# A reordered first stage, and roots taken on ScalarE and VectorE instead of GpSimd

### What does this kernel compute?

```python
mod = silu(c) @ w_ada + b_ada                       # shift, scale, gate
h = rmsnorm(x, norm_gain) * (1 + scale) + shift     # x / sqrt(mean(x*x) + 1e-6)
a, ga, u, v, gb, ma, mb = split(h @ w_in)           # 512 x 5, then 1024 x 2
ya = pool_mixer(a) * silu(ga)                       # trailing means over 2, 4, 8, 16 rows, then a linear map
yb = spatial_gate(gelu(u), layernorm(gelu(v))) * silu(gb)     # triangular product over chunks of 128 rows
merged = sigmoid(ma) * (ya @ w_branch_a) + sigmoid(mb) * (yb @ w_branch_b)
x = x + gate * (merged @ w_out)
y = rmsnorm(x, final_gain)
```

### What was edited?

Five things change.

1. `order`, first stage: the second warm step goes; a(3) of block 1's first half moves behind T(1,1) and E(1,1); the second halves a(0) and a(1) move ahead of X 12, and a(2), T2 and E2 ahead of X 13; a(3) stands behind the pair of tiles 12 and 13.
2. The roots of x's rows: ScalarE takes a square root with 1e-6 as its bias, and VectorE a reciprocal in place; GpSimd's addition and power go. VectorE's xn waits for the root of the pair at the pair's last tile's count.
3. GpSimd's shift weights wait for the root of tile 7, which it no longer computes itself.
4. The last output tile takes the same order as the others: its first half goes ahead of finishing the tile before it.
5. The stores of y count on one semaphore, and SyncE's 17 waits at the end become one for 16 x 17.

```diff
-    order += [("warm", 8, 1), ("T", 1, 0), ("E", 1, 0)] + pair(6) + [("W", "shift0"), ("W", "shift1"), ("W", "v")]
-    order += [("a", g, 1, 0) for g in range(4)] + [("T", 1, 1), ("E", 1, 1)]
-    order += [("X", 8), ("X", 9)] + pair(8) + [("X", 10), ("X", 11)] + pair(10)
-    order += [("a", 0, 1, 1), ("X", 12), ("X", 13)] + pair(12) + [("a", 1, 1, 1), ("X", 14), ("X", 15)]
-    order += [("a", 2, 1, 1), ("T", 2), ("E", 2), ("a", 3, 1, 1)]
+    order += [("T", 1, 0), ("E", 1, 0)] + pair(6) + [("W", "shift0"), ("W", "shift1"), ("W", "v")]
+    order += [("a", g, 1, 0) for g in range(3)] + [("T", 1, 1), ("E", 1, 1), ("a", 3, 1, 0)]
+    order += [("X", 8), ("X", 9)] + pair(8) + [("X", 10), ("X", 11)] + pair(10) + [("a", 0, 1, 1), ("a", 1, 1, 1)]
+    order += [("X", 12), ("a", 2, 1, 1), ("T", 2), ("E", 2), ("X", 13)] + pair(12) + [("a", 3, 1, 1), ("X", 14), ("X", 15)]
...
-        if t == outs[-1]:
-            order += before + [("out", t, 0), ("out", t, 1)]
-        else:
-            order += [("out", t, 0)] + before + [("out", t, 1)]
+        order += [("out", t, 0)] + before + [("out", t, 1)]
...
+            elif stage == "root":                                   # ScalarE
+                t0, t1 = at_
+                P = rows[t0]
+                act.wait_ge(s("eps_t"), at("eps_t", 0))
+                act.wait_ge(s("xx"), at("xx", t1 - 1))
+                e.activation(rr[0:P, t0:t1], ss[0:P, t0:t1], AF.Sqrt, bias=eps_t[0:P, :]).then_inc(s("x_sqrt"), up("x_sqrt", t1 - 1))
...
+            elif stage == "root":                                   # VectorE
+                t0, t1 = at_
+                P = rows[t0]
+                dve.wait_ge(s("x_sqrt"), at("x_sqrt", t1 - 1))
+                e.reciprocal(rr[0:P, t0:t1], rr[0:P, t0:t1]).then_inc(s("rr"), up("rr", t1 - 1))
...
-                dve.wait_ge(s("rr"), at("rr", t))
+                dve.wait_ge(s("rr"), at("rr", t if t % 2 or t < 4 or t == SAMPLE else t + 1))
...
+                if name == "shift0":
+                    pool.wait_ge(s("rr"), at("rr", 7))
...
-            elif stage == "root":                                   # GpSimd
-                t0, t1 = at_
-                pool.wait_ge(s("xx"), at("xx", t1 - 1))
-                root(rr[0:rows[t0], t0:t1], ss[0:rows[t0], t0:t1], rows[t0], "rr", list(range(t0, t1)))
...
-                    e.dma_start(out=out, in_=x_out[t][0:rows[t], :]).then_inc(s(f"d_y{t}"), up(f"d_y{t}", 0, 16))
-        for t in [SAMPLE] + outs:
-            sp.wait_ge(s(f"d_y{t}"), 16)
+                    e.dma_start(out=out, in_=x_out[t][0:rows[t], :]).then_inc(s("d_y"), up("d_y", t, 16))
+        sp.wait_ge(s("d_y"), 16 * 17)
```

More of the change, by code:

```diff
@@ L1096, in sp_program @@
                 sp.wait_ge(s("y_s"), at("y_s", 0))
-                e.dma_start(out=ys, in_=x_out[SAMPLE][:, :]).then_inc(s(f"d_y{SAMPLE}"), up(f"d_y{SAMPLE}", 0, 16))
+                e.dma_start(out=ys, in_=x_out[SAMPLE][:, :]).then_inc(s("d_y"), up("d_y", SAMPLE, 16))
             elif stage == "out" and at_ == [8, 0]:
@@ L1106, in sp_program @@
                     sp.wait_ge(s("y_left"), at("y_left", t))
-                    e.dma_start(out=out[:, 0:512], in_=x_out[t][:, 0:512]).then_inc(s(f"d_y{t}"), up(f"d_y{t}", 0, 16))
+                    e.dma_start(out=out[:, 0:512], in_=x_out[t][:, 0:512]).then_inc(s("d_y"), up("d_y", t, 16))
                 else:
                     sp.wait_ge(s("y"), at("y", t))
-                    e.dma_start(out=out, in_=x_out[t][0:rows[t], :]).then_inc(s(f"d_y{t}"), up(f"d_y{t}", 0, 16))
-        for t in [SAMPLE] + outs:
-            sp.wait_ge(s(f"d_y{t}"), 16)
+                    e.dma_start(out=out, in_=x_out[t][0:rows[t], :]).then_inc(s("d_y"), up("d_y", t, 16))
+        sp.wait_ge(s("d_y"), 16 * 17)
         sp.wait_ge(s("d_y_right"), 16)
```

### What does the profiler show before the change?

How to read it: one execution, slowest core, us unless ns; L and a number is a source line. 1 busy time by engine, 2 the same in 40 slices (tenths; PEclk the granted TensorE clock), 3 DMA queues, 4 the chain that set the end, 5 groups by cost and what they waited for, 6 DMA issues and landing times.

```text
span 438.4 us, 7415 instructions; the slowest of 8 cores (435.3 to 438.4 us)
## 1 busy us (share of the span) xinstructions
PE 404.5 (92%) x2434; PEld 220.1 (50%) x2448; DVE 235.4 (54%) x410; ACT 182.2 (42%) x323; POOL 108.3 (25%) x147
## 2 busy tenths in 40 slices
PE   0269799999999999999999999999999999999993
PEld 0234555445555565555555555554545555444441
DVE  0242664567799576942322323223227567788884
ACT  0617645887634333334222222221212222577765
POOL 1400550067400754020222122151112232300000
PEclk9987999999999999999999999999999999999997
DMA  7999997739995230085060000069910221396343
GB/s 163 213 285 340 239 161 120 187 52 146 159 168 88 40 59 2 0 108 85 2 102 1 1 1 0 1 82 159 213 76 1 84 109 54 86 322 272 161 166 154
DMA packets 28319, 51.15 MB, mean 117 GB/s; under 512 B 1551, under 2 KB 18439, under 8 KB 28265
## 3 DMA queue, kind: packets, MB, share of 16 engines
q0 software_dynamic: 17744, 18.88, 30.5%
q1 hardware_dynamic: 10393, 31.53, 22.0%
q10 hardware_dynamic: 144, 0.26, 0.2%
HBM read 60.71 MB, written 9.28 MB: 160 GB/s over the span
## 4 chain that ended last, share of the span: by engine, by line
PE 89%; DMA 6%; ACT 2%; issue 1%; DVE 1%; POOL 0%; ACTq 0%; DVEq 0%; POOLq 0%
PE pbk L377 45%; PE pbk L564 11%; PE pbk L453 7%; PE pbk L541 6%; PE pbk L536 6%; DMA w_scale<-w_ada 6%; PE pbk L475 6%; PE pbk L411 1%; PE pbk L511 1%; PE pbk L548 1%; PE pbk L556 1%; PE pbk L523 1%; PE pbk L464 1%; PE pbk L431 1%; ACT xlo L706 0%
## 5 line engine op out<-in xcount | busy, mean ns | idle before, releaser
L1026 POOL TENSOR_TENSOR mergedT<-sma,smb 128x412 bf16<-128x412 bf16 (+1 forms) x40 | 41.9, 1047 | 141.9 <-DVE smb L905 141.9
L902 DVE TENSOR_TENSOR sma<-pbk,sma 128x412 bf16<-128x412 f32 (+1 forms) x40 | 23.5, 588 | 98.1 <-PE pbk L536 97.3
L377 PE MATMUL pbk<-hT,w_ma 128*128 128x412 bf16 (+1 forms) x320 | 62.4, 338 | 0.0
L377 PE MATMUL pbk<-hT,w_mb 128*128 128x412 bf16 (+1 forms) x320 | 62.4, 337 | 0.0
L665 ACT ACTIVATE sma<-pbk 128x412 bf16<-128x412 f32 (+1 forms) x40 | 20.6, 514 | 95.7 <-PE pbk L377 95.5
L564 PE MATMUL pbk<-w_out,mergedT 128*128 128x512 bf16 x250 | 54.9, 379 | 0.3
L377 PEld LDWEIGHTS pbk<-hT,w_ma 128*128 128x128 bf16 x320 | 31.0, 97 | 25.2 <-issue 0.9
L377 PEld LDWEIGHTS pbk<-hT,w_mb 128*128 128x128 bf16 x320 | 31.2, 98 | 24.7
L564 PEld LDWEIGHTS pbk<-w_out,mergedT 128*128 128x128 bf16 x256 | 25.0, 98 | 30.1
L453 PE MATMUL pbk<-hT,w_a 128*128 128x512 bf16 (+1 forms) x156 | 31.5, 355 | 3.9 <-DVE hT L800 1.9
L541 PE MATMUL pbk<-ug,w_bab 128*128 128x412 bf16 (+1 forms) x160 | 34.5, 337 | 0.0
(11 more groups left out here) (155 smaller groups left out, 536.7 us busy)
## 6 DMA issues: line engine op xcount, KB each, us to landing
xin<-xp SPq DMA_DIRECT2D x8, 512.0 KB, 16.6
xhi<-xp SPq DMA_DIRECT2D x8, 512.0 KB, 19.3
w_f<-w_out SPq DMA_DIRECT2D x2, 2048.0 KB, 10.3
xlo<-xp SPq DMA_DIRECT2D x8, 512.0 KB, 9.7
yp<-xhi SPq DMA_DIRECT2D x8, 512.0 KB, 5.3
yp<-xlo SPq DMA_DIRECT2D x7, 512.0 KB, 2.6
w_scale<-w_ada POOLq DMA_DIRECT2D x2, 1024.0 KB, 21.9
wa_f<-w_in SPq DMA_DIRECT2D x2, 1024.0 KB, 25.5
```

Of the source, the lines that this page charges most:

```text
L377: ins = e.matmul(bk[:, 0:c1 - c0], w[:, k, j * 128:(j + 1) * 128], hT[:, k, c0:c1], start=k == 0, stop=k == 7)
L902: e.tensor_tensor(sma[n % 3][:, 0:w], bk[:, 0:w], sma[n % 3][:, 0:w], ALU.mult).then_inc(s("t1"), up("t1", (i, p)))
L1026: e.tensor_tensor(mergedT[:, i, c0:c1], sma[n][:, 0:c1 - c0], smb[n][:, 0:c1 - c0], ALU.add).then_inc(s("merged"), up("merged", (i, p)))
```

### How long did it take before?

| | us |
|---|---|
| median of three runs | 440.01 |
| the profiled execution's own time | 439.93 |
| its span, first to last instruction of the slowest core | 438.4 |
| spans of the eight cores | 435.3 to 438.4 |
| PE busy | 404.5 (92% of the span) |
| PEld busy | 220.1 (50%) |
| DVE busy | 235.4 (54%) |
| ACT busy | 182.2 (42%) |
| POOL busy | 108.3 (25%) |

### What was predicted before the run?

The prediction took TensorE to bound the kernel (89% of the chain), with removable idle time in the first stage and behind the last matmul. 4.30 + 0.45 = 4.75 off 439.93 gave 435.2 us, range 433.8 to 437.8.

### Faster or slower?

The kernel now needs 1.0% less time.

The changed kernel takes 435.40 us (median of 4 runs, 435.16 to 435.82) against 439.86 for the kernel before beside it (4 runs, 439.41 to 440.19): a ratio of 0.9900, with a 95% interval of 0.9883 to 0.9917. The prediction was 435.2, in a range of 433.8 to 437.8. All medians and ratios leave out the executions in which the cores of a die took some per cent longer at a lower granted clock. The profiled execution of after took 435.32, with a span of 433.2 on core 0, its slowest; the eight spans go from 431.8 to 433.2 (before: 435.3 to 438.4).

A forecast was written before the change was run, and what follows sets the result against it.

The forecast's parts named there:

- the 4.30: First stage: T2 starts 4.30 us earlier, 1.72 from the filler, about 0.85 the second copy's wait, 1.7 the bank.
- the bank's wait ahead of T2: First stage: T2 waits 1.76 us for a PSUM bank whose eviction queues on ScalarE; moving it gains 1.7.
- The table load: ScalarE's first square root needs a 1.283 us load, hidden behind tile 0's square; costed at nothing, 1.3 without that cover.
- the forecast of 0.7: Roots on ScalarE and VectorE: the multiply starts some 0.7 us after the sum is read, against 1.31 before.
- The thin covers: First stage: tiles 11 and 15 are ready only 0.6 and 0.3 us before T2 and T3 want them.
- the forecast's signs of being wrong: T2 or T3 waiting for VectorE, shift matmuls waiting for a DMA, half clock after 41 us, table loads beside every root.
- the rival of a late supplier: T2 or T3 waits for its last tiles, or T(1,0) comes later: 436.5 to 437 us; chance 0.13.
- the row on which the forecast rested: Old stage, 53.75 to 57.29 us: T2's transposes behind 1.76 idle kept the full clock, so clock loss was costed at 0.
- one fall: Rival: the clock falls once where the filler was, costing 2.4 us, for 437.6; chance 0.07.
- The margin of the shift weights: Ahead of the shift matmuls: the weights' later half lands at 66.0 us, with 1.6 to spare.
- Handing back: Rival: a later weight or constant lands no earlier, returning the gain, 439.2 to 440.8; chance 0.07 together with two falls.
- The last tile: Output stage's end: first half ahead of finishing tile 6 ends the work 0.45 us earlier, bounds -0.1 and 0.6.

The follow-up runs named there:

- the repeat: The changed kernel run once more with nothing altered: 435.78 us, ratio 0.9908 to the kernel before.
- the kernels that keep the clock: The changed kernel with 16 or 13 filler matmuls ahead of the scale products instead of 10, and six behind: 434.55 and 435.98 us with 16, 436.84 with 13.
- the kernel with doubled roots: The changed kernel with a second, unread square root on ScalarE behind each root of x's rows: 435.86 us, ratio 0.9900.
- 10 and 6 filler matmuls: The changed kernel with its 10 filler matmuls ahead of the scale products kept and six added behind them: 435.58 us, ratio 0.9896.
- 16 and 6: The changed kernel with 16 filler matmuls instead of 10 ahead of the scale products and six behind: 434.55 us, ratio 0.9884; again 435.98, 0.9881.

### Why was the prediction right, and where it was not?

| step, start in us | predicted | measured |
|---|---|---|
| T(1,0) | 41.43 | 41.18 |
| E(1,0) | 42.60 | 42.34 |
| T(1,1) | 46.18 | 45.96 |
| T2 | 51.2 | 50.98 |
| E2 | 53.26 | 53.03 |
| T3 | 58.04 | 57.81 |
| shift matmuls | 66.74 | 66.51 |

**The order.** Once the 0.25 by which a's first block ended sooner is taken off, every step is within 0.04 of its forecast, and the 4.30 is 4.28. The kernel with the filler kept shows the filler's 1.72 apart from the rest, and the one with only the filler out shows that the bank's wait ahead of T2 stays until the eviction moves.

**The roots.** The table load was hidden and came once, as forecast: tile 3's square started 0.3 later than in the earlier trace rows, at 18.75, and the products for scale waited for their weights behind it all the same, 1.71. From reading tile 15's sum (56.37) to its multiply (57.32) it took 0.95; the forecast of 0.7 from the end of the reading holds to 0.06. What the prediction did not say is that this part brings nothing by itself. In the old order it is a loss of 1.1, of which 0.38 is one root ahead of the eviction that T2 waits for; in the new order it saves 0.7 of the span, and the time with GpSimd's roots is the same. The statement that roots must be costed by where they stand in their queue was right, and no step put a price on this one in the old order.

**The thin covers.** Margins of 0.6 and 0.3 were forecast for T2 and T3; on the slowest core T3's was 0.53. On core 2, where tile 15's load came later, T3 waited 0.55 (0.73 in the repeat, 1.40 with the old store counts), and on core 4 of the repeat T2 waited 0.22. A wait of T2 or T3 for VectorE was one of the forecast's signs of being wrong; so the rival of a late supplier was there, on cores that were not the slowest. In the kernels that keep the clock it reaches the slowest core.

**The clock.** Cost at nothing, and nothing it was: from 38 us to the last matmul the full clock held on all eight cores of both profiled executions of the changed kernel. The Trainium skill (TensorE: Matmul & The Clock Gate, Part 4: PE-mode transpose) says that transposes do not count as TensorE being busy in the way that matmuls do. By the prediction's working that would have given 437.6, and 435.40 speaks against it here. But the row on which the forecast rested was less safe than it read: with a wait of 2.14 in the place of 1.76 the clock fell on four of eight cores, and around T(1,0) it fell behind waits of 0.94, 1.65 and 2.50 and held behind 1.00 and 1.08. By these rows a fall is a real risk at such a place; whether the transposes or the waits beside them bring it, they do not tell. The chance of 0.07 for one fall was low for a kernel whose T(1,0) is less well supplied. The price was mis-sized: 2.4 was taken from a stretch of 6.82 at half clock, where these falls lasted 3.41 and cost 1.4 to 1.6 around T(1,0) and 0.9 to 1.5 behind T2, so that one fall would have meant some 436.7 and not 437.6.

**The margin of the shift weights** was forecast as 1.6 and was 1.7: issued at 44.55, the later half landed at 65.7 (45.4 and 20.3), wanted at 67.4. Handing back did not happen. In the kernel with doubled roots one core waited 0.26 for them.

**The last tile** measured 0.45, the term of the sum; the rows of the working gave 0.41, rounded up. The stores' count is 0, as forecast (seventeen waits became one, where the prediction has sixteen); 0.2 more came behind the last matmul, within its bounds.

**The sum.** 4.75 was forecast off the span and 5.2 came: 0.25 before the changed part, 0.2 behind the last square. The step that failed is a silent one: that what lies around the span stays at 1.5. It was 2.1 to 2.7 in the four executions of after, and this took 0.6 back, so the time is right to 0.2 partly because two errors cancel, which is luck. It goes with the place of the roots. In the kernels with GpSimd's roots (before, the filler out in the old order, the new order with GpSimd's roots) it was 1.50 to 1.94 in 49 of 50 executions and 2.20 in one; in those with the roots on ScalarE and VectorE it was 1.54 to 2.72, and 1.97 or more in 26 of 48. The kernel that differs from after by the roots alone had 1.50 to 1.56, after 1.89 to 2.72 in its eight executions. It is not so in every execution: with the filler kept it was 1.54 to 1.82 in three, with only the roots moved 1.63 to 1.84 in six of nine. How the roots' place reaches outside the span stays open; no trace shows what happens there.

### What carries over to other kernels?

A wait for a PSUM bank can be a wait for the eviction's place in another engine's queue: here moving the eviction ahead of independent work took out 1.7 us without making any instruction faster. Price an instruction that is moved to another engine by what stands behind it there: the same roots made the kernel 1.1 us slower in the old order, with one ahead of the critical eviction, and cost nothing when the eviction had gone ahead. Compare the time with the span as well: 0.7 us that the roots saved inside the span did not reach the time. And before filling idle time to hold the clock, look at what arrives next: here a kept clock brought TensorE earlier to a load that had not landed.

### What did the runs show of the hardware that was not expected?

The clock's fall is not the same on all cores that run the same instructions. Behind nearly equal waits of 2.14 to 2.23 ahead of T2 four cores went to half and four did not, and around T(1,0) a wait of 0.94 was followed by a fall on one core (10 and 6 filler matmuls) while 1.08 was not on another (16 and 6). Also, the DMA engines had a share of 1.02 in the window from 38 to 52 us of after, so they were taken throughout. Tile 15's load, issued at 32 to 34 us, landed 20 to 23 us later, by core; that the transfers ahead of it set this time is argued from that share and was not tried.
